# Keys and values of a block projected together, slice by slice, in two PSUM banks

**Profile.** How to read it: one execution, slowest core, us unless ns; L and a number is a source line. 1 busy time by engine, 2 the same in 40 slices (tenths; PEclk the granted TensorE clock), 3 DMA queues, 4 the chain that set the end, 5 groups by cost and what they waited for, 6 DMA issues and landing times. The chain is left out here.

```text
span 767.0 us, 12058 instructions; the slowest of 8 cores (739.0 to 767.0 us)
## 1 busy us (share of the span) xinstructions
PE 651.2 (85%) x4918; PEld 517.4 (67%) x4918; DVE 328.4 (43%) x628; ACT 213.9 (28%) x401; POOL 183.8 (24%) x211
## 2 busy tenths in 40 slices
PE   2999959977539989899899989999399999899694
PEld 2899949965227777677678767788146767677582
DVE  2655656125315355243444454431321343332695
ACT  4323324115313212313122231231112132313341
POOL 0062792010014343333324331220000000000341
PEclk9999979989859999999899997999789999999898
DMA  7387744068856444445533643200699100000621
GB/s 213 118 221 202 233 160 138 33 217 242 239 165 212 150 138 150 136 162 149 139 107 124 216 150 138 81 25 29 168 326 336 52 1 1 0 15 1 221 108 55
DMA packets 41226, 106.80 MB, mean 139 GB/s; under 512 B 5138, under 2 KB 21074, under 8 KB 38100
## 3 DMA queue, kind: packets, MB, share of 16 engines
q1 hardware_dynamic: 37588, 85.07, 35.8%
q0 software_dynamic: 3584, 20.97, 8.6%
HBM read 93.07 MB, written 12.96 MB: 138 GB/s over the span
## 5 line engine op out<-in xcount | busy, mean ns | idle before, releaser
L158 PE MATMUL pp_ps<-kv_weights_high,pp_xh 128*128 128x512 f32 (+1 forms) x336 | 129.5, 385 | 7.1 <-DVE pp_xl L946 7.1
L159 PE MATMUL pp_ps<-kv_weights_low,pp_xh 128*128 128x512 f32 (+1 forms) x336 | 125.6, 374 | 0.0
L160 PE MATMUL pp_ps<-kv_weights_high,pp_xl 128*128 128x512 f32 (+1 forms) x336 | 125.3, 373 | 0.0
L158 PE MATMUL op_ps<-op_xh,op_wh 128*128 128x258 f32 x272 | 82.0, 301 | 15.7 <-DVE op_xl L324 14.0
L318 DVE TENSOR_TENSOR op_wl<-op_raw,op_wh 128x1024 fp32r<-128x1024 f32 x34 | 50.5, 1487 | 72.0 <-ACT op_wh L276 71.9
L160 PE MATMUL op_ps<-op_xh,op_wl 128*128 128x258 f32 x272 | 78.2, 287 | 0.0
L159 PE MATMUL op_ps<-op_xl,op_wh 128*128 128x258 f32 x272 | 78.1, 287 | 0.0
L158 PEld LDWEIGHTS pp_ps<-kv_weights_high,pp_xh 128*128 128x128 f32 x336 | 64.8, 193 | 18.3 <-DVE pp_xl L946 7.4
L160 PEld LDWEIGHTS pp_ps<-kv_weights_high,pp_xl 128*128 128x128 f32 x336 | 64.6, 192 | 10.8
L159 PEld LDWEIGHTS pp_ps<-kv_weights_low,pp_xh 128*128 128x128 f32 x336 | 64.9, 193 | 9.4
L986 DVE STREAM_TRANSPOSE pp_turned<-pp_nat 128x2048 f32<-128x2048 f32 x16 | 37.0, 2310 | 67.4 <-DMA pp_kp<-cache_kpe,keep_index 67.4
(11 more groups left out here) (294 smaller groups left out, 1068.3 us busy)
## 6 DMA issues: line engine op xcount, KB each, us to landing
op_raw<-w_tiles SPq DMA_DIRECT2D x34, 512.0 KB, 4.9
pp_xr<-x_oth_t SPq DMA_DIRECT2D x14, 512.0 KB, 5.2
pp_rows<-x_oth SPq DMA_DIRECT2D x14, 512.0 KB
qm_raw<-w_kv SPq DMA_DIRECT2D x10, 512.0 KB, 6.2
mg_w_rest<-w_out SPq DMA_DIRECT2D x9, 512.0 KB, 8.3
s_keys<-pp_latent_t SPq DMA_DIRECT2D x14, 192.0 KB, 3.7
mid_w_mem<-w_mem SPq DMA_DIRECT2D x4, 512.0 KB, 5.6
mid_w_mem<-w_mem SPq DMA_DIRECT2D x1, 2048.0 KB, 12.6
```

The costliest lines, as they stand in the source:

```text
L158: pe.matmul(out, high_w, high_x, start=start, stop=False)
L159: pe.matmul(out, high_w, low_x, start=False, stop=False)
L160: return pe.matmul(out, low_w, high_x, start=False, stop=stop)
```

**Timings so far.**

| | us |
|---|---|
| median of 3 runs | 762.44 |
| the runs | 761.82, 762.44, 766.14 |
| span of the profiled execution, slowest core (core 2) | 767.0 |
| spans of the 8 cores | 739.0 to 767.0 |
| TensorE matmul busy | 651.2 (85% of the span) |
| TensorE weight load busy (overlaps) | 517.4 (67%) |
| VectorE, ScalarE, GpSimd busy | 328.4, 213.9, 183.8 |
| mean granted TensorE clock, core 2 | 0.938 |

**Computes.**

```python
z = rms_norm(h, norm_g) @ w_in
rq, rk, rv, cq, ckv, kpe, mq, gate = split(z)
rk = rope(rk, pos) * HEAD_DIM ** -0.5              # keys of the retention
ckv, kpe = rms_norm(ckv, kvnorm_g), rope(kpe, pos) # latents
S = S * s_dec + einsum('bjhd,bjhe->bhde', k * k_dec, v)   # state of the retention
# for the new tokens, over the pages of the cache:
s_past = einsum('bqhc,bkc->bhqk', q_lat, ckv_past) + einsum('bqhr,bkr->bhqk', q_pe, kpe_past)
p = softmax(concat([s_past, s_new]) * MLA_SCALE)
o = einsum('bhqk,bkc->bqhc', p, ckv_past)
```

**Patch.** In the third slot nothing changes. In the first, TensorE makes keys and values together: for every slice of the contraction three matmuls into the keys' bank, then three into the values' bank. In the second slot it makes no projection any more. The keys' signal comes with the last matmul of the keys in the last slice, the values' signal three matmuls later.

```diff
-                def product(s, p):
+                def keys_and_values(s):
                     j = s % 2
-                    at, w = PARTS[p]
-                    if p == 0:
-                        pe.wait_ge(x_lo, s + 1)
+                    pe.wait_ge(x_lo, s + 1)
                     if s >= 1:
-                        pe.wait_ge((k_ok, v_ok, c_ok)[p], s)
+                        pe.wait_ge(k_ok, s)
+                        pe.wait_ge(v_ok, s)
                     for i in range(KD):
-                        mm = split_product(pe, (ps_k, ps_v, ps_c)[p][:, 0:w], xh[j][:, i, :], xl[j][:, i, :], kv_high[:, i, at:at + w],
+                        for p in range(2):
+                            at, w = PARTS[p]
+                            mm = split_product(pe, (ps_k, ps_v)[p][:, 0:w], xh[j][:, i, :], xl[j][:, i, :], kv_high[:, i, at:at + w],
+                                               kv_low[:, i, at:at + w], i == 0, i == KD - 1)
+                            if i == KD - 1:
+                                mm.then_inc(pr_ok, 1)
+
+                def latents(s):
+                    j = s % 2
+                    at, w = PARTS[2]
+                    if s >= 1:
+                        pe.wait_ge(c_ok, s)
+                    for i in range(KD):
+                        mm = split_product(pe, ps_c[:, 0:w], xh[j][:, i, :], xl[j][:, i, :], kv_high[:, i, at:at + w],
                                            kv_low[:, i, at:at + w], i == 0, i == KD - 1)
                     mm.then_inc(pr_ok, 1)
 ...
-                    if s < OTHERS:
-                        product(s, p)
+                    if s < OTHERS and p == 0:
+                        keys_and_values(s)
+                    if s < OTHERS and p == 2:
+                        latents(s)
```

**Estimate beforehand.** The prediction took TensorE to bound the stage. Its terms, 28 + 18 + 6, summed to 52 us of loss; it forecast 813 us, range 787 to 833, a little under the sum because some pairs may have slack.

**Effect.** New time over old: 1.070, so slower.

The changed kernel took 816.27 us (median of 4 runs, 813.35 to 818.06), the kernel before 762.13 us in the same comparison: a ratio of 1.070, 95% interval 1.066 to 1.075. It is slower, by some 54 us. Some executions, with a lower granted clock on one die, take longer; the ratios leave them out, the medians of the experiments hold them.

What follows compares the result with a forecast made beforehand.

Steps and rivals of the forecast that it cites:

- The pace of the products stays at 0.23 us: Key and value products on TensorE: back to back, 512-column starts 0.23 us apart; all 48 per block kept.
- Five long stalls grow by the values' 5.6 us each, 28 us: TensorE before a page's scores, five pairs of blocks: stall grows from 3.6 to about 9 us, 28 us in all.
- What moves is the end of the keys: Keys finish 5.6 us later; the 18.8 us chain from there to the scores keeps its length but loses cover.
- Six short stalls of about 3 us, 18 us: Even blocks: page turn stands behind VectorE's rotation, giving TensorE a new stall of about 3 us at six steps, 18 us.
- 6 us for the clock: TensorE's granted clock around stalls: longer stalls should cost some 6 us more; the present stall's 30 us lost 3 us.

**Why the prediction was right, and which step of it was not.**

The main cause of the outcome is the place of the values' product, not its banks. Before, its 5.6 us of TensorE work ran after the state product and the values of a page's step, while GpSimd weighed the keys and issued the next gather behind that, and the page landed and was turned. After the change it runs ahead of the state product, and the waits begin when it is over. TensorE's idle time before the scores of a page rose from 12.6 to 52.8 us (mean of eight cores). A kernel that makes all keys and then all values in the first slot differs from the kernel before in the place of the values' product alone, and it was 4.1% slower; alternating the slices, which makes the keys late as well, brought the 7.0%. With GpSimd's gather moved ahead of the weighing and VectorE's turn moved ahead of the rotation the ratio to the kernel before fell from 1.070 to 1.008, with nothing changed in the products.

The time was forecast at 813 us, from a sum of 28 us for long stalls, 18 for short ones and 6 for the clock; 816.27 was measured.

- *The pace of the products stays at 0.23 us.* Right. The mean step between starts is 0.233 us across a change of bank and 0.234 within one, and with both moves the ratio to the kernel before is 1.008 with alternation and 1.007 without. The Trainium skill, on the page "TensorE: Matmul & The Clock Gate", section "A second HAM failure mode: psum-queue depth-cycling", tells of a kernel in which cycling through PSUM banks made TensorE pause often enough to swing its clock. This case's trace shows no such pause for two banks that alternate every three products: 0.233 us from start to start at the change.
- *Five long stalls grow by the values' 5.6 us each, 28 us.* Right in number and size: over the eight cores the five came to 7.5 us before and 36.8 after, 29.2 more, 5.8 us each.
- *What moves is the end of the keys.* This step failed for the long stalls. With the keys' products put back ahead of the values' in the same slot, so that the keys end 5.6 us earlier, the five long stalls stayed (5.6 to 7.5 us on the slowest core) and the ratio was still 1.041; for the short ones the step held, they fell from 16.0 to 1.7 us (mean of eight cores). What holds that chain is the state product, which releases the weighing: the trace has the rotation done at 265.1 and the weighing start at 267.0, released by TensorE. The kernel before showed it already: there the weighing waited 5.58 us for the state product and started 1.3 us after the rotation was done. That the size came out all the same is luck: with alternating slices keys and values end only three products, 0.7 us, apart, so a chain that starts at the keys and one that starts at the state product behind the values shift by the same 5.6 us.
- *Six short stalls of about 3 us, 18 us.* Right in kind and number, too large in size. They measure 5.1 us once, 1.8 three times and 2.7 twice, 16.0 us, but the same six places had 5.0 us before (mean of eight cores), most of it at the first, so 11.0 us are new. The turn put ahead of the rotation took the 16.0 us down to 1.1. In the trace of the changed kernel VectorE kept to its written order: a turn whose gather had gone out 20 us earlier started only when the rotation ended, at 351.4. The Trainium skill, page "PSUM — Partial Sum Buffer", section "Engine vs sequencer instructions", states that the queues of ScalarE, VectorE and GpSimd are strictly first in, first out; the trace agrees in these rows.
- *6 us for the clock.* Too small. The stage became 51.2 us longer and TensorE's idle time before the scores explains 40.2 of it; 11.0 are left. An estimate from the rows of all cores gives about the same: per core some five more scores of a page ran at the slow pace (2.36 instead of 1.32 us), 17 more products of 512 columns (0.43 us apart instead of 0.23) and 19 more of 320 columns (0.27 instead of 0.15), 5.5 + 3.3 + 2.3 = 11.1 us.

By term, then, 28 + 18 + 6 was forecast, and 29.2 + 11.0 + 11.0 was measured as the mean of the cores. The total came so near because the short stalls were 7 us smaller and the clock 5 us dearer than assumed, which is luck.

**What to carry to other kernels.**

In a pipeline where every engine has a fixed order, a block of work on the bottleneck engine is also cover for what the others do meanwhile. Before moving it, list what starts after it in the new order (here a state product, and behind it a weighing, a gather, a turn) and ask what is left to run while that goes on. Where a move exposes such a chain, look at the order of the small instructions on the idle engines: the transfer that is needed last should not stand behind arithmetic that it does not need, but the same moves in a kernel that has cover can cost time: made together in the kernel before, they cost 1.4%.

**What the runs showed of the hardware.**

- In the changed kernel, after TensorE had stood idle for 5.1 to 9.1 us (six times on each of the eight cores), its granted clock was 0.50, 1.2 of 2.4 GHz, and the scores of a page took 2.36 us. After 1.8 to 2.7 us of idle time it was 1.00 over the first 1.2 us of the scores in all but two of 40 places (0.84 and 0.93); where these scores ran in one go, a page mostly took 1.32 to 1.42 us. In the kernel before, a stall of 3.6 us was followed by scores that began at 1.00, one of 3.42 us by scores that began at 0.53. Under continuous work behind the stall of 9.13 us the clock came back at about 286.5, 5 us after the scores began at 281.35.
- Changing the PSUM bank every three products of 512 columns changed neither their pace (0.233 us at the change, 0.234 within a bank) nor the time of the kernel (ratios 1.008 and 1.007).
- The pace differed between chips: 0.233 us from start to start in the traces of the first comparison, 0.239 to 0.246 on the cores of chips 5 and 3, save two cores of one trace of chip 3, which kept 0.233. What set it is not shown.
- A page's gather took 9.2 us from GpSimd's first issue to the start of its turn on core 6 of the changed kernel (269.23 to 278.39), and 7.8 us on core 0 of another chip when it went out 5 us earlier after the keys' copy (265.03 to 272.86).
